# Ten modulation blocks by fused product-and-sum on VectorE instead of small matmuls on TensorE

## The edit

The weights of blocks 0 to 9 of layer 1 are transposed on the host, so that a block holds 512 outputs as 4 x 128 partitions with 1024 inputs along the free dimension. The two condition vectors come copied to all partitions (1 MB), silu is taken of them on ScalarE in the first MLP, and VectorE makes each block's 8 results (4 chunks x 2 vectors) with `scalar_tensor_tensor` over 1024 elements and a sum into one column. The fill queue of the plan gives one such product every eighth turn, in place of 32 small matmuls and 12 empty turns. The first two blocks are queued later in the opening stages, and the blocks stand two, two, two, one and one behind the w1 stages, where they stood one, one, two, two and two.

```diff
             if x[1] == "end":
                 self.add("modfin", x[0])
                 self.release(x[0])
+            elif BY_POOL(x[0]):
+                self.product(x)
+
+    def product(self, x):
+        self.add("modp", *x)
...
     def spread(self, b, gap=12):
         self.ensure(b)
         self.queued.add(b)
+        if BY_POOL(b):
+            for i in range(8):
+                self.fill.extend([(b, i)] + [None] * 7)
+            self.fill.append((b, "end"))
+            return
         self.add("modq", b, gap)
         self.fill.extend([(b, i) for i in range(32)] + [(b, "end")] + [None] * gap)
...
+def BY_POOL(b):
+    return b[1] == 1 and b[2] < 10
...
-    extras0 = [[("mod", 1, 0)], [("mod", 1, 1)]] + [... for i, hbs in enumerate(((2,), (3,), (4, 5), (6, 7), (8, 9)))] + [[("rload",)]]
+    extras0 = [[("mod", 1, 0)], [("mod", 1, 1)]] + [... for i, hbs in enumerate(((2, 3), (4, 5), (6, 7), (8,), (9,)))] + [[("rload",)]]
...
-        mixed[22:22] = [("mods", b) for b in ents[1]]
-        mixed[17:17] = [("mods", b) for b in ents[0]]
+        if l == 0:
+            mixed[26:26] = [("silus",)] + [("mods", b) for b in ents[0] + ents[1]]
+            mixed[14:14] = [("loadc",)]
+        else:
+            mixed[22:22] = [("mods", b) for b in ents[1]]
+            mixed[17:17] = [("mods", b) for b in ents[0]]
...
+    scB = bf(45056, 2048).rearrange("p (n k) -> p n k", n=2)
+    cB = f32(67584, 2048)
+    prod = [bf(67584, 1024), bf(69632, 1024)]
...
         if kind == "mod":
-            return PMOD, b
+            return (MPA, (b, 7)) if BY_POOL(b) else (PMOD, b)
...
+            elif kind == "silus":
+                act.wait_ge(CB, 0)
+                ac(scB.rearrange("p n k -> p (n k)"), cB, AF.Silu).then_inc(SILB.of(0), 1)
...
-                dve.wait_ge(PMOD, b)
+                if BY_POOL(b):
+                    pv = modT[:, l, c0:c0 + 4, :]
+                    dve.wait_ge(MPA, (b, 7))
+                else:
+                    dve.wait_ge(PMOD, b)
...
+            elif kind == "modp":
+                b, i = a
+                n_ = order_of[b, i]
+                c, n = i // 2, i % 2
+                dve.wait_ge(SILB, 0)
+                dve.wait_ge(SLOT[slot[b]], b)
+                if n_ >= 2:
+                    dve.wait_ge(MPA, by_order[n_ - 2])
+                nc.vector.scalar_tensor_tensor(out=prod[n_ % 2], in0=wsl[:, slot[b], c * 1024:(c + 1) * 1024], scalar=1.0, in1=scB[:, n, :],
+                                               op0=ALU.mult, op1=ALU.mult, accum_out=modT[:, b[1], 4 * b[2] + c, n:n + 1]).then_inc(MPA.of((b, i)), 1)
...
+            elif kind == "loadc":
+                sp.wait_ge(NKO[0], 0)
+                for t in range(3):
+                    sp.wait_ge(NST, (0, 1, t))
+                dma(out=cB, in_=d_cb[:, :]).then_inc(CB.of(0), 16)
...
+                sp.wait_ge(MPA, by_order[len(by_order) - 1])
...
+    wm[1, 0:10] = f(w_mod)[1, :, 0:5120].T.reshape(10, 4, 128, 1024).transpose(0, 2, 1, 3).reshape(10, 128, 4096)
```

More of the change, by code:

```diff
@@ L167, in make_plan @@
     mods = [("mod", 0, hb) for hb in range(4, 12)]
-    extras0 = [[("mod", 1, 0)], [("mod", 1, 1)]] + [[("mod", 1, hb) for hb in hbs] + [("rtab", i)] for i, hbs in enumerate(((2,), (3,), (4, 5), (6, 7), (8, 9)))] + [[("rload",)]]
+    extras0 = [[("mod", 1, 0)], [("mod", 1, 1)]] + [[("mod", 1, hb) for hb in hbs] + [("rtab", i)] for i, hbs in enumerate(((2, 3), (4, 5), (6, 7), (8,), (9,)))] + [[("rload",)]]
     extras1 = [[("mod", 1, 10)], [("mod", 1, 11)]]
@@ L423, in mlp @@
                 P.spread(e[1])
+            elif e[0] in ("loadc", "silus"):
+                add(*e)
             else:
@@ L563, in program @@
     d_sr = din("sr", [2, 4, 128, 512])
-    d_cst = din("cst", [128, 170])
+    d_cst = din("cst", [128, 170]); d_cb = din("cb", [128, 2048])
     d_wmod = din("w_mod", [2, 12, 128, 4096])
@@ L687, in program @@
     PMOD, MODD, GS = sig("mod_mm"), sig("mod_bias"), sig("mod_gain")
+    CB, SILB, MPA = sig("cond_in", 16), sig("silu_wide"), sig("mod_summed")
     RTA, RTD = sig("rtab_act"), sig("rtab_dve")
@@ L793, in summed @@
         return norm != (0, 0) and not isinstance(part, tuple)
+    by_order = [st[1:] for st in steps if st[0] == "modp"]
+    order_of = {x: n for n, x in enumerate(by_order)}
     SQ = {}
@@ L1960 @@
     wrp = np.stack([wrp[:, :, 0][..., _DK], wrp[:, :, 1]], axis=2)
+    wm = f(f(w_mod).reshape(2, 8, 128, 12, 512).transpose(0, 3, 2, 1, 4).reshape(2, 12, 128, 4096))
+    wm[1, 0:10] = f(w_mod)[1, :, 0:5120].T.reshape(10, 4, 128, 1024).transpose(0, 2, 1, 3).reshape(10, 128, 4096)
     shared = {
-        "w_mod": f(f(w_mod).reshape(2, 8, 128, 12, 512).transpose(0, 3, 2, 1, 4).reshape(2, 12, 128, 4096)),
+        "w_mod": wm,
         "wqkv": f(f(attn_w_qkv)[0][:, _QKV].reshape(8, 128, 3, 512).transpose(2, 1, 0, 3).reshape(3, 128, 4096)),
@@ L1978 @@
         m = dict(shared)
+        m["cb"] = np.ascontiguousarray(np.broadcast_to(cc.reshape(1, 2048), (128, 2048)))
         xc = np.concatenate([x_sample[i], x_prompt[2 * i:2 * i + 2].reshape(512, D)], axis=0)
```

## What the kernel has to compute

```python
def adaln_params(cond, w, b):
    m = (jax.nn.silu(cond) @ w + b)[:, None, :]      # (B, 1024) @ (1024, 6144)
    return jnp.split(m, 6, axis=-1)
...
for i in range(DEPTH):
    mc = adaln_params(c_ctx[None, :], w_mod[i], b_mod[i])
    ms = adaln_params(c, w_mod[i], b_mod[i])
    ...                                              # mixer: attention (layer 0), retention (layer 1)
    xp = xp + mc[2] * op
    xs = xs + ms[2] * os_
    hp = modulate(rms_norm(xp, norm_g[i, 1]), mc[3], mc[4])
    hs = modulate(rms_norm(xs, norm_g[i, 1]), ms[3], ms[4])
    xp = xp + mc[5] * sq_relu_mlp(hp, mlp_w1[i], mlp_w2[i])
    xs = xs + ms[5] * sq_relu_mlp(hs, mlp_w1[i], mlp_w2[i])
```

## Where the time went without the edit

| | |
|---|---|
| time, median of three (lowest) | 1267.49 us (1266.43 us) |
| profiled execution: its own time | 1265.33 us |
| its span, slowest of 8 cores (all 1261.4 to 1264.3) | 1264.3 us |
| busy PE, DVE, ACT, POOL | 94%, 59%, 42%, 18% |
| granted TensorE clock of the cores, mean | 0.987 to 0.997 |
| small modulation matmuls, both layers | 88.4 us busy, x640 |
| chain that ended last: PE, DMA, DVE | 81%, 6%, 5% |

### One profiled run, no edit

One profiled execution on the slowest core, in us unless ns is written; L12 is line 12 of the kernel. 1 busy time (PEld: TensorE's weight loads), 2 busy tenths in 40 slices (PEclk: granted clock), 3 DMA queues, 4 the chain that ended last, 5 costly groups with the idle time before them and its releaser, 6 DMA issues.

```text
span 1264.3 us, 21928 instructions; the slowest of 8 cores (1261.4 to 1264.3 us)
## 1 busy us (share of the span) xinstructions
PE 1189.7 (94%) x7423; PEld 635.9 (50%) x7555; DVE 749.7 (59%) x1275; ACT 530.1 (42%) x796; POOL 225.3 (18%) x304
## 2 busy tenths in 40 slices
PE   1788999999999999999999999998999999999996
PEld 0443677644444444444456665755444444444445
DVE  3475455467556765674774736464766556755647
ACT  1567999665121122113665554544751221122133
POOL 3121233041000000001423323234400000000021
PEclk9999999999999999999999999999999999999999
DMA  9931756506725445756023240507037313131104
GB/s 183 221 68 34 153 107 109 87 18 138 128 46 94 71 73 91 113 89 100 1 34 70 49 98 20 118 1 133 1 67 134 67 34 68 34 67 34 34 17 184
DMA packets 23611, 100.79 MB, mean 80 GB/s; under 512 B 3664, under 2 KB 9424, under 8 KB 13904
## 3 DMA queue, kind: packets, MB, share of 16 engines
q0 software_dynamic: 11840, 79.17, 36.8%
q1 hardware_dynamic: 11664, 20.21, 4.9%
HBM read 160.19 MB, written 11.53 MB: 136 GB/s over the span
## 4 chain that ended last, share of the span: by engine, by line
PE 81%; DMA 6%; DVE 5%; issue 4%; ACT 3%; POOL 0%; DVEq 0%; ACTq 0%; POOLq 0%; SPq 0%
PE ps L1006 26%; PE ps L1018 20%; PE ps L979 11%; PE ps L1032 6%; PE ps L942 4%; PE ps L919 3%; PE ps L1046 2%; DMA wsl<-wqkv 2%; DMA wsl<-w_mod 2%; DVE xT L1406 2%; PE ps L1058 2%; ACT arena L1151 2%; PE ps L880 1%; DVE arena L1398 1%; PE ps L1131 1%
## 5 line engine op out<-in xcount | busy, mean ns | idle before, releaser
L1151 ACT ACTIVATE arena<-ps 128x512 f32<-128x512 f32 (+1 forms) x328 | 247.8, 772 | 465.6 <-PE ps L1006 429.5
L1006 PE MATMUL ps<-hT,wsl 128*128 128x512 bf16 x1503 | 335.5, 379 | 1.5
L1406 DVE SCALAR_TENSOR_TENSOR xT<-ps,modT,xT 128x512 f32<-128x512 f32 (+1 forms) x392 | 284.0, 737 | 82.5 <-PE ps L979 52.1
L1018 PE MATMUL ps<-arena,wsl 128*128 128x512 bf16 x1123 | 254.4, 378 | 1.1
L1398 DVE TENSOR_TENSOR arena<-arena 128x512 bf16<-128x512 f32 x192 | 131.9, 692 | 194.4 <-ACT arena L1151 194.4
L1006 PEld LDWEIGHTS ps<-hT,wsl 128*128 128x128 bf16 x1536 | 148.4, 98 | 178.3
L1018 PEld LDWEIGHTS ps<-arena,wsl 128*128 128x128 bf16 x1152 | 106.6, 97 | 126.9
L979 PE MATMUL ps<-arena,wsl 128*128 128x512 bf16 (+1 forms) x628 | 127.3, 357 | 2.5 <-DVE wsl L1402 1.8
L1715 POOL DMA_DIRECT2D wsl<-w x32 | 17.2, 539 | 435.6 <-PE ps L1006 173.6
L979 PEld LDWEIGHTS ps<-arena,wsl 128*128 128x128 bf16 x640 | 62.4, 98 | 62.8 <-issue 3.2
L827 PE MATMUL ps<-scT,wsl 128*128 128x2 bf16 x640 | 88.4, 165 | 3.1 <-DVE maskt L1406 0.9
(11 more groups left out here) (137 smaller groups left out, 1192.0 us busy)
## 6 DMA issues: line engine op xcount, KB each, us to landing
wsl<-w POOLq DMA_DIRECT2D x32, 1024.0 KB, 10.0
wsl<-w_mod POOLq DMA_DIRECT2D x24, 1024.0 KB, 11.2
wsl<-wr POOLq DMA_DIRECT2D x8, 1024.0 KB, 10.8
xT<-xin POOLq DMA_DIRECT2D x2, 2048.0 KB, 31.6
yT<-xT SPq DMA_DIRECT2D x8, 512.0 KB, 2.6
wsl<-wqkv POOLq DMA_DIRECT2D x3, 1024.0 KB, 22.9
ns<-rsr SPq DMA_DIRECT2D x11, 256.0 KB, 4.4
xT<-xin SPq DMA_DIRECT2D x1, 2048.0 KB, 13.6
```

The costliest lines, as they stand in the source:

```text
L1006: ins = mm(ps[:, bk, :], w8(("w1", l, g))[:, kc, oc * 128:(oc + 1) * 128], hT[:, kc, tsl(t)], start=kc == 0, stop=kc == 7)
L1018: ins = mm(ps[:, bk, :], w4(("w2", l, g))[:, kc, oc * 128:(oc + 1) * 128], h1[:, G["units", l, g, t], kc, :], start=kc == 0, stop=kc == 3)
L1151: return nc.scalar.activation(out=out, in_=in_, func=func, **kw)
L1406: return nc.vector.scalar_tensor_tensor(out=out, in0=in0, scalar=scalar, in1=in1, op0=op0, op1=op1)
```

## On the chip

New time over old: 1.0199, so slower.

The changed kernel takes 1291.27 us (median; 1290.6 to 1292.35) against 1266.96 us: ratio 1.0199, interval 1.0187 to 1.0212, so 24.3 us slower. (One of the four executions of the kernel before took 1477.71 us; it counts in that median and not in the ratio, and the median of the other three is 1266.43 us.) Whether the kernel is slower by more than 2% is not decided by this: 2% lies inside the interval. The profiled execution took 1291.03 us, with a span of 1290.0 us on its slowest core, core 3; its other cores lie between 1280.3 and 1290.0 us.

What follows compares the result with a forecast made beforehand. The first MLP was taken as bound by TensorE, without idle time. Waits of 43 us lost against 7.5 us won gave about 35 us, somewhat less if waits overlap: 1300 us, range 1276 to 1322.

Steps and rivals of the forecast that it cites:

- Ten blocks taken from TensorE give back 7.5 us: First MLP: small matmuls hide between large ones, a block costs some 0.75 us, so removing ten gains about 7.5 us.
- A product takes 1.28 us: VectorE: each of 80 products over 1024 elements was estimated at 1.28 us, 102 us in all.
- The rival in which it runs at the bfloat16 product's rate: Products near 0.7 us, VectorE keeps up, slots cost 6 to 8 us, time stays 1267 us; within 2% got 24%.
- A block keeps its slot for 65 turns of the queue, not 45: Weight slots, first MLP: a block was said to hold its slot for 65 turns of the fill queue, before 45.
- Two borders cost 11 us each: TensorE idle 11 us at two stage borders, as the next w2 load waits for the second block's last product.
- The last product's place in the plan: By plan, the last product lies five w1 groups, 8.4 us, ahead of the w2 stage; the load takes 10.0 us.
- VectorE's lag: VectorE ends w2 stages about 7 us late and doesn't catch up in w1 stages; 7 to 9 us of lag.
- 3 us at a third border: First MLP: 3 us of TensorE idle at a third stage border.
- 3 us ahead of the first w2 stage: 3 us of TensorE idle there; its slot was said to come free four groups before the stage.
- 15 us of bank waits in six w2 stages: First MLP: TensorE waits for PSUM banks, some 2 us per w2 stage, 15 us over six.
- somewhat less: The loss of about 35 us would be somewhat smaller if waits overlap; no size was given.

## Afterwards

### Why the prediction was right, and where its terms were off

The prediction said slower, by about 35 us, 1300 us with 1276 to 1322 as its range; the kernel became 24.3 us slower, 1291.27 us. It gave 74% to slower by over 2% and 24% to within 2%; the ratio of 1.0187 to 1.0212 stands on that border and doesn't choose between the two.

**The main cause is that weight slots come free too late for the next w2 block, at the two longest waits because a VectorE that runs late still reads modulation blocks in them.** On the slowest core TensorE sat idle for 20.6 us at three stage borders, and behind each wait its clock stayed at half for 3.3 us or longer, 6.5 us more. With only the order of the loads changed, w2 blocks first, the kernel took 1274.6 us. The rest is VectorE itself: 80 products more than it can take in beside the residual additions. With the loads reordered, they cost 15.6 us (1274.6 us, against 1259.0 with the products cut to 8 elements as well).

Point by point:

- *Ten blocks taken from TensorE give back 7.5 us, not their busy time.* Right. With the products cut to 8 elements and the loads reordered, what is left of the change made the kernel 8.9 us faster (1258.98 against 1267.9 us, 7 to 11 by the interval). The figure came from two stages of the same work, 20.72 us without small matmuls and 22.22 us with 64 of them; most of the 88.4 us of busy time on the page is overlap.
- *A product takes 1.28 us.* Right: 1.213 us and 0.079 us for reading out the sum, of which some overlaps: what follows a product starts 1.15 us after it. The rival in which it runs at the bfloat16 product's rate, near 0.7 us, falls with that. The Trainium skill, "VectorE: DVE Perf Modes", section "The perf-mode tier table", gives the plain two-tensor product a doubled rate when all is bfloat16 in SBUF and has no row for the fused form; here the fused form, bfloat16 in SBUF, showed no such rate.
- *A block keeps its slot for 65 turns of the queue, not 45.* The 45 is misread: the plan gives the slot back behind the 32nd small matmul, at turn 33, and the 12 empty turns come after that. So the hold doubled; no term of the sum was worked out from it.
- *Two borders cost 11 us each because the load is issued too late.* Right in mechanism, a little too large: 8.7 and 8.05 us. The last product's place in the plan was reckoned 8.4 us ahead of the border and VectorE's lag 7 to 9 us. With the short products, whose lag is small, the load went out 6.5 us ahead, since VectorE takes a product only after the squares queued in front of it; with the full ones 2.1 us ahead, so the lag was about 4.4 us. Both figures were too large and partly cancel, which is luck. The load itself took 10.8 us, where the median before was 10.0.
- *3 us at a third border, 3 us ahead of the first w2 stage.* The first didn't occur: the block asked for there arrived in time. The second was 3.84 us, and 3.76 with short products, so it comes from the order alone.
- *15 us of bank waits in six w2 stages.* This is the term that was mis-sized most. The six stages were 13.9 us longer than at full speed, but only 7.4 of those are the banks, in the three stages without a wait for weights ahead of them; in the other three VectorE had caught up during the idle stretch and the slow matmuls behind it, and what they lost, 6.5 us, is the clock. With the loads reordered there are no such stretches, and the same six stages lose 16.0 us. The prediction added waits that partly stand in for each other, and named that only as "somewhat less".
- *The clock was not in the sum.* Granted 1.00 until the idle stretch and 0.50 behind it, for 3.3 us or longer, three times on the slowest core: 3.05, 1.8 and 1.7 us. That these 6.5 us left out nearly make up for 7.6 us too many at the banks, so that the loss inside the stages came out near 15, is luck.

The sum on the slowest core: 20.6 us ahead of the stages, 13.9 us inside them, 8.9 us won, 25.6 us; the spans of the slowest cores differ by 1290.0 - 1264.3 = 25.7 us. That the two agree to a tenth is chance. The cores of the kernel before already lie up to 2.9 us apart, and by TensorE's timelines the first MLP alone took 27.0 us longer on the slowest core (325.7 against 298.6), the rest 1.3 us less.

### What to carry to other kernels

Price work on TensorE by what the stage gains without it, not by its busy time: 32 two-column matmuls between large ones cost 0.75 us here, with 4.4 us of busy time. Before moving work to a half idle engine, look at the stage it goes to, not at the mean: VectorE, at 59% over the span of the kernel before, was busy for 18 of 20.7 us in its w2 stages. And where work reads from a shared ring of buffers, moving it to a slower engine also moves the release of the buffer; what stands next in the ring should then be what is needed last.

### What the runs showed of the hardware

- TensorE's clock after a wait. It was 1.00 up to the waits, and 0.50 in the first 3.5 us behind the waits of 8.70 us and, on core 7, of 6.43 us; behind one of 3.84 us it was 0.50 for 3.4 us and 0.71 over the next 4; behind one of 3.76 us, with the products cut to 8 elements, a window of 3.45 us was granted 0.57 on average; behind one of 2.17 us in the same kernel it stayed at 1.00. The stages behind the waits of 3.76 us and longer lost 1.7 to 3.05 us on the slowest cores, and the loss doesn't grow with the wait: 3.05 us behind 3.84, 1.79 behind 8.70. The Trainium skill, "TensorE: Matmul & The Clock Gate", section "What's actually happening", gives the idle array 1.2 GHz; the trace agrees with its 0.50 of 2.4 GHz.
- The same loads are not as late on every core. Waits for weights in the first MLP of the changed kernel, first on core 3 and then on core 7:

```profile
PE ps L1047 <- DMA wsl<-w: 20.6, 3, 8.7
```
```profile
PE ps L1047 <- DMA wsl<-w: 14.3, 3, 6.4
```

  Four cores waited 20.6 to 20.9 us, four 13.5 to 14.5 us, and their spans differ accordingly (1288.2 to 1290.0 and 1280.3 to 1282.1 us). The slower four set the time. The traces show more: of each pair of neighbours (cores 0 and 1, 2 and 3, 4 and 5, 6 and 7) one waited long and the other short, and the load ahead of the longest wait took 10.8 to 11.1 us from issue to use on the one and 8.0 to 8.5 us on the other. In all four executions the spans of each pair lie 5.4 to 8.5 us apart, and which of the two is ahead changes. With the loads reordered, and no wait for weights left, the pairs lie 1.5 to 2.6 us apart. That the two cores of a pair hold up each other's loads would fit this, but no run tried it.
- A fused product with a sum is two instructions on VectorE, the second of 79 ns, and it overlaps nearly whole with what follows: behind a product of 1.22 us that starts at 421.72 us on core 3, the sum's read-out and the next square both start at 422.87 us.
